# A layer of a hybrid encoder on eight cores: the values of the linear attention with tokens as the stationary side, in two parts of float32r

## The chip, the cores and the metric

The kernel runs on all 8 cores of one Trainium2 chip. Each core takes 128 of the 1024 tokens of a prompt and one of 8 short sample sequences of 16 tokens, and nothing is exchanged between cores. The metric is the device time of the slowest core, in microseconds (us). The engines are named TensorE (PE in the profile), VectorE (DVE), ScalarE (ACT), GpSimd (POOL) and SyncE (SP), which issues the DMA transfers.

## The reference, cut to what matters

Layer norms, the feed-forward part and the forgetting attention (FoX) are not touched by the change; of them it matters only that their steps stand in the same lists of work. The gated linear attention (GLA) has 4 heads with keys of 128 and values of 256 numbers:

```python
proj = x @ w_in                       # split: ... qb, kb (512 each), vb (1024), rb, a1, ga, gb
la = log_sigmoid(a1 @ w_a2 + b_a2) / 16
b = cumsum(la)                        # within a block of 64 tokens
a = einsum('bhtc,bhtsc,bhsc->bhts', q, decay, k)         # decay = exp(b_t - b_s), s <= t
o = a @ v + (q * exp(b)) @ S
S_new = exp(b_last) * S + (k * exp(b_last - b))^T @ v
```

So a core needs the values v = x @ w_vb of its own tokens, and the state S of all tokens before them. S is taken without forming old values: with K the decayed keys of the past tokens, S = (K^T X) w_vb. K^T X is the gathered product, once per head 128 x 1024.

## The kernel before

**Layout and stages.** Activations are held turned: the 128 partitions are a block of features, the columns are tokens. A core has W = 146 own columns (16 of its sample, 2 tokens ahead of its own as a halo, 128 own: slices `SA`, `HA`, `MA`). Weights come in chunks of 128 x 1024 float32 (512 KB) through a ring of 5 slots (`ring`, line 233). SyncE issues load n + 5 when TensorE is done with chunk n (`load`, line 1909). Chunks 0 to 11 are the projections of past and own tokens, 12 to 15 and 16 to 19 are the queries of FoX and GLA (own tokens alone), 20 to 27 the gathered product (`gather`, line 677), 28 to 35 the values (`vb`, line 687), 36 to 43 `rb`, then the gates `ga` and `gb`, the output projections, and the feed-forward part.

**Two kinds of product.** A plain float32 product (`own_chunk`, line 561) goes through the array in four passes, seen in the trace as two records. Where many columns move, the kernel splits both sides into a high part rounded to float32r and the rest, and makes three float32r products of one pass (`split_mm`, line 551: high x high, high x low, low x high). ScalarE makes the high part of a weights chunk (`split`, line 1096, into one of 3 slots), VectorE the low part in place of the raw chunk (`split`, line 1356). Before the change the chunks below 12 and 20 to 27 are split so; the values are not.

**Values and state.** In `vb` chunk c (of 8) has weights as the stationary side: 8 plain products with 146 moving columns give 128 features of the own values, turned; 8 plain products of the gathered product `gt` (stationary, one head's 128 keys) with the chunk's 128 columns give half a head's state `S_p`. Later steps need the values with tokens as partitions, so `v_turn` (line 793) transposes them in TensorE, in slots 23 and 24, and `v_turn_small` (line 800) does it for sample and halo.

**One order for all engines.** `PLAN` is a list of steps, and every engine walks the same list, doing its part of each step and waiting on semaphores; within an engine nothing overtakes. The 44 chunks from 16 (the GLA queries) on are slots 0 to 43: slots 0 to 3 GLA queries, 4 to 11 gather, 12 to 19 values, 20 to 27 `rb`. Behind the chunk of a slot come its extra steps. The FoX attention works in four pairs of heads with four steps each: scores (FS), maxima (FM), spread and sums (FB, FX), output (FP). In FS TensorE makes scores, ScalarE adds biases, and VectorE takes maxima over tiles; in FB TensorE spreads the maxima, VectorE subtracts them (`fox_shift`), ScalarE takes exponentials, and in FX VectorE sums them (`fox_sums`). FP needs the sums. Slots of these steps are set by hand:

```python
        FOX_AT = [(1, 4, 5, 7), (7, 9, 10, 12), (12, 14, 15, 17), (17, 19, 20, 23)]
```

GLA's own part has 7 levels. Level l is `level_log` on VectorE and an exponential on ScalarE (lvA, slot 20 + 2l, but 19 for l = 0), `level_scale` on VectorE (lvB, slot 21 + 2l, for l = 0 in slot 20 behind the first spread), and a product on TensorE with VectorE's masked copy (lvC, slot 22 + 2l). `sample_scores` (SS, line 740) is in slot 23. In a slot FoX steps stand ahead of levels, and these ahead of the sample's steps. PSUM has 8 banks, taken in turn by `take` (line 279) and given back by who reads them last. In slot 12 SyncE also issues loads of two sample caches (512 KB each) and three stores (step "sampin").

Of the kernel before, what the change touches and what calls it, by code (L numbers as in the profile page):

```python
# [25 lines left out]
P = 128  # L26
D = 1024
KT = D // P
# [121 lines left out]
def build(nc, wts, wfa, xnat, xall, xown, pown, params, padm, clf, ck, cv, s0,  # L150
          o_y, o_k, o_v, o_f, o_st, o_ss, o_cv):
    ctx = ExitStack()
    with ctx:
# [31 lines left out]
        def raw(name, *dims):  # L185
# [7 lines left out]
                  ("mx", 2 * QF), ("mt", 8), ("dg", 2 * QF), ("sums", 2 * QF), ("dl", 3 * H_B), ("vb", KT * W))  # L193
# [3 lines left out]
        place(off["vb"], ("low", XC))  # L197
# [4 lines left out]
              ("qs", H_B * W), ("ks", H_B * W))  # L202
# [10 lines left out]
        place(e2, ("gt", KT * 512))  # L213
        e4 = place(e2, ("h", NC_FF * W), ("U", 2 * 2 * WU), ("yc", 2 * 2 * W))
        place(e2, ("vM", 2 * 512), ("vSH", DV), ("ksM", 512), ("ksS", P), ("ksH", P))
        place(e4, ("S_lo", H_B * DV), ("S_f", H_B * DV), ("s0", H_B * DV), ("AT", H_B * P), ("ASH", W), ("AD", H_B * HB), ("rc", QF))
# [29 lines left out]
        vbT = at("vb", KT, W)  # L246
# [11 lines left out]
        gt = at("gt", KT, 512)  # L258
        vM, vSH = at("vM", KT, P), at("vSH", 2, P)
        ksM, ksS, ksH = at("ksM", H_B, P), at("ksS", P), at("ksH", P)  # L260
        S_lo, S_f, rc, half = at("S_lo", H_B, DV), at("S_f", H_B, DV), at("rc", QF), at("S_lo", 2, 4, QF)
# [52 lines left out]
        s_kth = sem("kt_hi_ready")  # L314
# [55 lines left out]
        for j in range(4):  # L370
# [5 lines left out]
            if j == 1:  # L376
                step("decO")
        extra = {}
# [4 lines left out]
        FOX_AT = [(1, 4, 5, 7), (7, 9, 10, 12), (12, 14, 15, 17), (17, 19, 20, 23)]  # L383
# [21 lines left out]
        extra[20].insert(extra[20].index(("FB", 6)) + 1, ("lvB", 0))  # L405
# [3 lines left out]
        extra_at(23, "vT", 0)  # L409
        extra_at(24, "vT", 1)  # L410
# [127 lines left out]
        def _(pe):  # L538
# [148 lines left out]
            def vb(n, c):  # L687

                o = take(pe, "vb", c)
                own_chunk(n, o[:, 0:W], xo).then_inc(filled("vb", c), 1)  # L690
                for k in range(KT if c == 0 else 0):
                    read(pe, "G", k)
                w = weights(n)
                h = slice(c // 2 * DK, (c // 2 + 1) * DK)
                o = take(pe, "S", c)
                for k in range(KT):
                    ins = mm(o[:, 0:P], gt[:, k, h], w[:, k, :], start=(k == 0), stop=(k == KT - 1))  # L697
                done(n, ins, "S", c)
# [94 lines left out]
            def v_turn(g):  # L793
                o = take(pe, "vT", g)
                for c in range(4):
                    read(pe, "vb", 4 * g + c)
                    ins = tr(o[:, c * P:(c + 1) * P], vbT[:, 4 * g + c, MA], ident)
                ins.then_inc(filled("vT", g), 1)

            def v_turn_small():  # L800
                o = take(pe, "vTs")
                for i in range(2):
                    for h in range(H_B):
                        ins = mm(o[32 * h:32 * h + SH, i * P:(i + 1) * P], vbT[:, 2 * h + i, 0:SH], ident, start=True, stop=True)
                ins.then_inc(filled("vTs"), 1)
# [19 lines left out]
            def state_main(g):  # L825
                for i in range(2):
                    read(pe, "vT", i)
# [26 lines left out]
            def gla_out(h):  # L854
                if h == 0:
# [5 lines left out]
                    for c in range(KT):  # L861
                        read(pe, "S", c)
# [132 lines left out]
            for s, *a in PLAN:  # L995
# [16 lines left out]
                elif s == "G":  # L1012
                    gather(*a)
                elif s == "vb":
# [19 lines left out]
                elif s == "vT":  # L1034
                    v_turn(*a)
                elif s == "vTs":
                    v_turn_small()
# [40 lines left out]
        def _(act):  # L1078
# [99 lines left out]
            def vb(n, c):  # L1178
# [162 lines left out]
        def _(dve):  # L1341
# [216 lines left out]
            def state_halo():  # L1558
                dve.wait_ge(s_dlr, 3)
                for c in range(KT):  # L1560
                    read(dve, "S", c)
# [522 lines left out]
```

## Time and profile before

| | |
|---|---|
| median of 3 runs | 553.87 us (553.86 to 554.02) |
| the profiled execution | 554.36 us |
| spans of its cores | 550.3 to 552.4 us |
| TensorE busy | 539.0 us, 98% of the span |
| VectorE, ScalarE, GpSimd busy | 246.5, 197.5, 49.9 us |
| mean granted clock of TensorE | 0.993 to 0.995 of full |
| DMA | 92.43 MB, 167 GB/s on average |

The profile is of one execution, on one of the slowest cores; times of rows count from its start. A row of the timeline has start, duration, engine, line, operation, tile written and read, shape, and how many instructions it merges. A matmul's duration includes the time in which the next ones already run, so the cost of one in a row of many is the distance of starts.

### The profile page before, as it was taken

What the parts mean: (1) busy time and instruction counts of PE and PEld (TensorE: products, weight loads), DVE (VectorE), ACT (ScalarE), POOL (GpSimd) and SP (SyncE); (2) the same over time, 40 slices, a digit from 0 to 9 for tenths busy, and PEclk for the clock granted to TensorE, in tenths of its full rate; (3) what the DMA queues carried; (4) which work ended last, traced back from release to release, by engine and by line L of the source; (5) the groups of instructions that cost most, each with busy time, mean ns of one, the idle gap of its engine ahead of it and who ended that gap; (6) DMA issues with size and microseconds to landing.
All of it is one profiled execution on the core that took longest, in us unless ns stands there. A gap on an engine that the chain in (4) does not pass through costs nothing.

```text
span 552.1 us, 10239 instructions; the slowest of 8 cores (550.3 to 552.4 us)
## 1 busy us (share of the span) xinstructions
PE 539.0 (98%) x4184; PEld 514.2 (93%) x4184; DVE 246.5 (45%) x610; ACT 197.5 (36%) x398; POOL 49.9 (9%) x144
## 2 busy tenths in 40 slices
PE   7999999999999999999999999999999999999992
PEld 4989999999999888899998999998999999999992
DVE  3612504550005557445754416223886666400375
ACT  4543568782137354234323544003300000000454
POOL 0000000000001002000001000011333333210011
PEclk9999999999999999999999999999999999999997
DMA  8951111112125332273555646886788999888741
GB/s 225 311 199 38 39 40 39 39 45 71 38 77 176 103 106 76 80 233 115 168 180 183 198 153 195 265 263 201 223 267 275 286 283 279 272 263 270 249 131 44
DMA packets 26302, 92.43 MB, mean 167 GB/s; under 512 B 2936, under 2 KB 3848, under 8 KB 26128
## 3 DMA queue, kind: packets, MB, share of 16 engines
q1 hardware_dynamic: 26256, 91.79, 53.4%
q8 instruction: 33, 0.54, 0.4%
q14 instruction: 13, 0.11, 0.1%
HBM read 89.44 MB, written 2.34 MB: 166 GB/s over the span
## 4 chain that ended last, share of the span: by engine, by line
PE 96%; DMA 1%; DVE 1%; ACT 1%; SPq 0%; issue 0%; ACTq 0%; DVEq 0%
PE ps L566 42%; PE ps L553 11%; PE ps L554 11%; PE ps L555 11%; PE ps L973 8%; PE ps L697 3%; PE ps L711 1%; PE ps L734 1%; DMA x_raw_raw<-xall 1%; PE ps L877 1%; PE ps L784 1%; PE ps L660 1%; PE ps L574 1%; PE ps L668 1%; ACT sb L1223 0%; PE ps L832 0%
## 5 line engine op out<-in xcount | busy, mean ns | idle before, releaser
L566 PE MATMUL ps<-sb 128*128 128x146 f32 (+1 forms) x1824 | 235.9, 288 | 0.0
L566 PEld LDWEIGHTS ps<-sb 128*128 128x128 f32 x1824 | 230.6, 189 | 1.7 <-issue 1.0
L1088 ACT ACTIVATE sb<-ps 128x146 f32<-128x146 f32 (+6 forms) x134 | 47.6, 380 | 136.3 <-PE ps L555 82.1
L553 PE MATMUL ps<-xp_hi_r,ring_hi_r 128*128 128x348 f32 (+1 forms) x288 | 93.8, 326 | 1.5 <-DVE xp_lo_r L1354 1.0
L554 PE MATMUL ps<-xp_lo_r,ring_hi_r 128*128 128x348 f32 (+1 forms) x288 | 92.7, 322 | 0.0
L555 PE MATMUL ps<-xp_hi_r,ring_lo_r 128*128 128x348 f32 (+1 forms) x288 | 92.7, 322 | 0.0
L1351 DVE SCALAR_TENSOR_TENSOR sb<-sb 128x146 f32<-128x146 f32 (+2 forms) x178 | 59.8, 390 | 42.3 <-ACT sb L1094 39.3
L553 PEld LDWEIGHTS ps<-xp_hi_r,ring_hi_r 128*128 128x128 f32 x288 | 54.3, 188 | 4.2 <-DVE xp_lo_r L1354 3.2
L554 PEld LDWEIGHTS ps<-xp_lo_r,ring_hi_r 128*128 128x128 f32 x288 | 54.4, 189 | 0.1
L555 PEld LDWEIGHTS ps<-xp_hi_r,ring_lo_r 128*128 128x128 f32 x288 | 54.3, 188 | 0.0
L973 PE MATMUL ps<-sb 128*128 128x146 f32 x352 | 44.0, 287 | 0.0
L973 PEld LDWEIGHTS ps<-sb 128*128 128x128 f32 x352 | 43.9, 189 | 0.0
L1229 ACT ACTIVATE sb<-sb 128x146 f32<-128x146 f32 x22 | 7.2, 326 | 78.9 <-DVE sb L1351 78.9
L1351 DVE SCALAR_TENSOR_TENSOR sb<-sb,ps 128x146 f32<-128x146 f32 (+1 forms) x28 | 10.0, 378 | 49.0 <-PE ps L973 35.9
L1215 ACT ACTIVATE sb<-sb 128x146 f32<-128x146 f32 x8 | 3.3, 418 | 79.2 <-DVE sb L1613 79.2
L1354 DVE TENSOR_TENSOR ring_lo_r<-sb,ring_hi_r 128x1024 fp32r<-128x1024 f32 (+2 forms) x22 | 23.2, 1072 | 13.9 <-ACT ring_hi_r L1088 13.7
L1856 POOL TENSOR_SCALAR sb<-sb 128x146 f32<-128x146 f32 x44 | 20.4, 473 | 26.6 <-DVE sb L1679 26.3
L553 PE MATMUL ps<-kt_hi_r,ring_hi_r 128*128 128x512 f32 x56 | 22.7, 405 | 0.0
L1354 DVE TENSOR_TENSOR kt_lo_r<-ps,kt_hi_r 128x512 fp32r<-128x512 f32 x7 | 4.4, 682 | 40.4 <-ACT kt_hi_r L1088 40.4
L554 PE MATMUL ps<-kt_lo_r,ring_hi_r 128*128 128x512 f32 x56 | 22.1, 396 | 0.0
L555 PE MATMUL ps<-kt_hi_r,ring_lo_r 128*128 128x512 f32 x56 | 22.1, 395 | 0.0
L1088 ACT ACTIVATE ring_hi_r<-sb 128x1024 fp32r<-128x1024 f32 (+2 forms) x22 | 20.7, 947 | 2.6 <-DMA sb<-wts 2.1
(193 smaller groups left out, 524.5 us busy)
## 6 DMA issues: line engine op xcount, KB each, us to landing
sb<-wts SPq DMA_DIRECT2D x146, 512.0 KB, 4.8
x_raw_raw<-xall SPq DMA_DIRECT2D x8, 521.0 KB, 10.7
sb<-xnat SPq DMA_DIRECT2D x8, 448.0 KB, 3.3
sb<-params SPq DMA_DIRECT2D x1, 1382.5 KB, 19.8
sb<-wts SPq DMA_DIRECT2D x4, 256.0 KB, 9.2
sb<-xown SPq DMA_DIRECT2D x1, 584.0 KB, 21.1
o_y<-sb SPq DMA_DIRECT2D x4, 146.0 KB
sb<-ck SPq DMA_DIRECT2D x1, 512.0 KB, 7.8
```

The costliest lines, as they stand in the source:

```text
L553: mm(out, w, x, start=first, stop=False)
L554: mm(out, w, y, start=False, stop=False)
L555: return mm(out, l, x, start=False, stop=last)
L566: ins = mm(out, w[:, k0 + k, :], x[:, k, :], start=(k == 0), stop=(k == nk - 1))
L574: ins = mm(o[r:r + FA, 0:c1 - c0], wfat[:, k, :], xpr[k][:, c0:c1], start=(half == 0), stop=(half == 1))
L697: ins = mm(o[:, 0:P], gt[:, k, h], w[:, k, :], start=(k == 0), stop=(k == KT - 1))
L973: ins = mm(dn_bank[out][:, 0:W], w[:, i, :], h_all[:, k, :], start=(k == 0), stop=(k == NC_FF - 1))
L1088: return act.activation(out, in_, ACT.Copy, scale=scale)
L1229: act.activation(y, y, ACT.Gelu_apprx_tanh).then_inc(s_gel, 1)
L1351: return dve.scalar_tensor_tensor(out=out, in0=in0, scalar=scalar, in1=in1, op0=op0, op1=op1)
L1354: return dve.tensor_tensor(out, a, hi.bitcast(F32), ALU.subtract)
L1856: pool.tensor_scalar(y[:, a, :], u[:, a, 0:W], tap(0, a, c), tap(3, a, c), ALU.mult, ALU.add).then_inc(s_cv0, 1)
```

## The change

Own values and state of a head are now computed with tokens (or keys) as the stationary side, 256 value columns moving, all in float32r of two parts and three products. The host lays out the values weights anew: two chunks per head, each holding four blocks of 128 rows with all 256 columns of the head.

- The values chunks 28 to 35 join the split ones. `xo` is split once (step "xosplit", behind the third chunk of the FoX queries, chunk 14), the gathered product is split when it leaves PSUM (ScalarE `gt_hi`, VectorE `gt_lo`).
- A values chunk is 12 + 12 float32r products with 256 moving columns; two chunks complete one head's own values (`vM`, already with tokens as partitions) and state. `v_turn` is gone.
- The 18 rows of sample and halo are done by a new step `vb_small` ("vs") with plain float32 products: 32 stationary columns, so four products stand side by side in column tiles. It reads both raw chunks of a head and so stands two chunks ahead of the head's first, ahead of VectorE's in-place low part. `v_small` adds the four partial sums by a product with stacked identities, in place of `v_turn_small`, in slot 25.
- The two last FoX pairs have other slots, and lvB of level 0 stands ahead of the slot-20 steps.

```diff
-        SPLIT = [n for n in range(NVB) if n < NQA or n >= NG]
+        SPLIT = [n for n in range(NRB) if n < NQA or n >= NG]
...
             lead = LEAD + (NG - LEAD - 1 <= n < NG - 1)
+            if n + lead in range(NVB, NRB, 2):
+                PLAN.append(("vs", n + lead, (n + lead - NVB) // 2))
...
+            if j == 2:
+                step("xosplit")
...
-        FOX_AT = [(1, 4, 5, 7), (7, 9, 10, 12), (12, 14, 15, 17), (17, 19, 20, 23)]
+        FOX_AT = [(1, 4, 5, 7), (7, 9, 10, 12), (13, 16, 17, 19), (19, 22, 23, 26)]
...
-        extra[20].insert(extra[20].index(("FB", 6)) + 1, ("lvB", 0))
+        extra[20].insert(1, ("lvB", 0))
...
-        extra_at(23, "vT", 0)
-        extra_at(24, "vT", 1)
...
+            def vb_small(n, h):
+
+                o = take(pe, "vbs", h)
+                for part in range(2):
+                    w = weights(n + part).rearrange("p (k i) c -> p k (i c)", k=4)
+                    for i in range(4):
+                        ins = mm(o[32 * i:32 * i + 32, 0:DV], xo[:, 4 * part + i, 0:32], w[:, i, :], start=(part == 0), stop=(part == 1))
+                ins.then_inc(filled("vbs", h), 1)
+
+            def vb(n, j):
+
+                h, part = j // 2, j % 2
+                if j == 0:
+                    pe.wait_ge(s_xol, 1)
+                if part == 0:
+                    vb_banks[h] = [take(pe, name, h) for name in ("vbM", "S")]
+                om, os = vb_banks[h]
+                w, l = [a.rearrange("p (k i) c -> p k (i c)", k=4) for a in split_weights(n)]
+                for i in range(4):
+                    k = 4 * part + i
+                    first, last = part == 0 and i == 0, part == 1 and i == 3
+                    mm(om[:, 0:DV], xoh[:, k, MA], w[:, i, :], start=first, stop=False)
+                    mm(om[:, 0:DV], xoh[:, k, MA], l[:, i, :], start=False, stop=False)
+                    ins = mm(om[:, 0:DV], xol[:, k, MA], w[:, i, :], start=False, stop=last)
+                if part:
+                    ins.then_inc(filled("vbM", h), 1)
+                c = slice(h * DK, (h + 1) * DK)
+                for i in range(4):
+                    k = 4 * part + i
+                    if h == 0:
+                        read(pe, "G", k)
+                    first, last = part == 0 and i == 0, part == 1 and i == 3
+                    mm(os[:, 0:DV], gth[:, k, c], w[:, i, :], start=first, stop=False)
+                    mm(os[:, 0:DV], gth[:, k, c], l[:, i, :], start=False, stop=False)
+                    ins = mm(os[:, 0:DV], gtl[:, k, c], w[:, i, :], start=False, stop=last)
+                if part:
+                    done(n, ins, "S", h)
+                else:
+                    ins.then_inc(s_vpart, 1)
+                    chunk_done[n] = (s_vpart, h + 1)
...
             def split(n):
                 i, w, j = n % SLOTS, width(n), SPLIT.index(n)
                 dve.wait_ge(s_wh, j - 1)
+                if n >= NVB:
+
+                    product(dve, "vbs", (n - NVB) // 2)
                 minus(ring_l[i][:, 0:w], ring[:, i, 0:w], ring_h[j % HI_SLOTS][:, 0:w]).then_inc(s_wl, 1)
...
+                elif s == "G":
+                    o = product(dve, "G", a[1])
+                    dve.wait_ge(s_gth, a[1] + 1)
+                    minus(gtl[:, a[1], :], o, gth[:, a[1], :]).then_inc(drained("G", a[1]), 1)
```

## Rows read from the trace of the kernel before

**Rows 1.** The page: busy time of TensorE; the chain that ended last, by engine.

```profile
PE 539.0 (98%) x4184; PEld 514.2 (93%) x4184; DVE 246.5 (45%) x610; ACT 197.5 (36%) x398; POOL 49.9 (9%) x144
PE 96%; DMA 1%; DVE 1%; ACT 1%; SPq 0%; issue 0%; ACTq 0%; DVEq 0%
```

**Rows 2.** Windows: length, busy time by engine (instructions), granted clock, DMA share, GB/s.

```profile
170.00:228.00 58.00, 58.00 (x371) 49.42 (x370) 36.45 (x62) 28.75 (x60) 4.64 (x5) 1.00 0.35 109
228.00:268.00 40.00, 40.00 (x404) 39.16 (x403) 17.97 (x44) 13.42 (x43) 0.00 (x0) 1.00 0.46 148
```

**Rows 3.** Timeline of TensorE: own products of three values chunks' starts, maxima behind.

```profile
235.97 2.26 PE L566 MATMUL ps<-sb 128*128 128x146 f32 x16
...
239.86 2.16 PE L566 MATMUL ps<-sb 128*128 128x146 f32 x16
...
243.64 0.60 PE L719 MATMUL ps<-sb 128*65 128x128 f32 x4
```

**Rows 4.** Timeline of TensorE: sample scores, the two turnings, a head's output.

```profile
279.68 0.69 PE L748 MATMUL ps<-sb 128*32 128x256 f32 x16
280.30 0.66 PE L797 MATMUL ps<-sb 128*128 128x128 f32 x4
...
286.08 0.63 PE L804 MATMUL ps<-sb 128*18 128x128 f32 x16
...
321.99 1.50 PE L877 MATMUL ps<-sb 128*128 128x130 f32 x12
```

**Rows 5.** Timeline of TensorE: float32r products, of 348 and of 512 columns.

```profile
53.51 0.32 PE L553 MATMUL ps<-xp_hi_r,ring_hi_r 128*128 128x348 f32 x1
...
56.38 0.33 PE L553 MATMUL ps<-xp_hi_r,ring_hi_r 128*128 128x348 f32 x1
...
198.00 0.40 PE L555 MATMUL ps<-kt_hi_r,ring_lo_r 128*128 128x512 f32 x1
...
202.91 0.39 PE L555 MATMUL ps<-kt_hi_r,ring_lo_r 128*128 128x512 f32 x1
```

**Rows 6.** The page's groups: VectorE's low parts of weights and turned keys.

```profile
L1354 DVE TENSOR_TENSOR ring_lo_r<-sb,ring_hi_r 128x1024 fp32r<-128x1024 f32 (+2 forms) x22 | 23.2, 1072 | 13.9 <-ACT ring_hi_r L1088 13.7
...
L1354 DVE TENSOR_TENSOR kt_lo_r<-ps,kt_hi_r 128x512 fp32r<-128x512 f32 x7 | 4.4, 682 | 40.4 <-ACT kt_hi_r L1088 40.4
```

**Rows 7.** Timeline: TensorE's spread of the third pair, VectorE's last sum of it.

```profile
247.85 0.61 PE L725 MATMUL ps<-sb 65*128 65x130 f32 x4
...
253.26 0.29 DVE L1432 TENSOR_TENSOR sb<-sb 128x130 f32<-128x130 f32 x1
```

**Rows 8.** Timeline: TensorE's next work after the last scores, VectorE's last maximum.

```profile
260.10 2.26 PE L566 MATMUL ps<-sb 128*128 128x146 f32 x16
...
264.37 0.29 DVE L1432 TENSOR_TENSOR sb<-sb 128x130 f32<-128x130 f32 x1
```

**Rows 9.** Timeline: `level_log`, its exponential on ScalarE, `level_scale`, of level 0.

```profile
269.50 0.41 DVE L1507 TENSOR_TENSOR sb<-sb 128x256 f32<-128x256 f32 x1
...
270.29 0.63 ACT L1185 ACTIVATE sb<-sb 128x512 f32<-128x512 f32 x1 [2.05 <-DVE sb L1508]
...
271.77 0.75 DVE L1516 TENSOR_TENSOR sb<-sb 128x256 f32<-128x256 f32 x2
```

**Rows 10.** DMA: loads 33 (231 to 233), 35 (243 to 245), all of 200:290.

```profile
sb<-wts SPq DMA_DIRECT2D x1, 512.0 KB, 6.2
...
sb<-wts SPq DMA_DIRECT2D x1, 512.0 KB, 3.9
...
DMA to landing us min/median/max: 3.1/3.4/6.4
```

**Rows 11.** TensorE's last matmuls, the window behind them, and its first matmuls.

```profile
542.01 0.66 PE L942 MATMUL ps<-sb 128*128 128x146 f32 x4
...
544.00:546.00 2.00, 0.00 (x0) 0.00 (x0) 1.93 (x5) 0.28 (x1) 1.49 (x2) 0.84 0.00 0
...
L592 PE MATMUL ps<-sb x10: 592/877/1219, 1.4 to 7.7; 128*128 128x512 f32 x10
```

More of the change, by code:

```diff
@@ L685, in gather @@
                 done(n, ins, "G", dc)
[L687 to L698, printed above, removed]
+            vb_banks = {}
@@ L791, in level, with v_small @@
                     ins.then_inc(filled("lvs", l), 1)
[L793 to L800, printed above, removed]
+            def v_small():
                 o = take(pe, "vTs")
-                for i in range(2):
-                    for h in range(H_B):
-                        ins = mm(o[32 * h:32 * h + SH, i * P:(i + 1) * P], vbT[:, 2 * h + i, 0:SH], ident, start=True, stop=True)
+                for h in range(H_B):
+                    read(pe, "vbs", h)
+                    ins = mm(o[32 * h:32 * h + SH, 0:DV], const(C_LEVS + 4 * SH, SH), vq[:, h, :], start=True, stop=True)
                 ins.then_inc(filled("vTs"), 1)
@@ L860, in gla_out @@
                     pe.wait_ge(s_qh, H_B)
-                    for c in range(KT):
-                        read(pe, "S", c)
+                    for g in range(H_B):
+                        read(pe, "S", g)
+                        read(pe, "vbM", g)
                     pe.wait_ge(s_s0, 16)
@@ L1013, in _ @@
                     gather(*a)
+                elif s == "vs":
+                    vb_small(*a)
                 elif s == "vb":
@@ L1033, in _ @@
                     level(*a)
-                elif s == "vT":
-                    v_turn(*a)
                 elif s == "vTs":
-                    v_turn_small()
+                    v_small()
                 elif s == "ksT":
@@ L1559, in state_halo @@
                 dve.wait_ge(s_dlr, 3)
-                for c in range(KT):
-                    read(dve, "S", c)
+                for g in range(H_B):
+                    read(dve, "S", g)
                 for h in range(H_B):
@@ L1893, in _ @@
                 elif s == "A0":
-                    for c in range(KT):
-                        read(pool, "S", c)
+                    for g in range(H_B):
+                        read(pool, "S", g)
                     pool.memset(sb[:, off["AT"]:off["AD"] + H_B * HB], 0.0).then_inc(s_at0, 1)
@@ L1959, in _ @@
                 elif s == "A0":
-                    for c in range(KT):
-                        read(sp, "S", c)
+                    for g in range(H_B):
+                        read(sp, "S", g)
                     sp.dma_start(s0t, s0).then_inc(s_s0, 16)
```

58 lines of the change are left out of this document (39 added, 19 removed).

## The prediction

> **What bounds the kernel now.** I read three things in this order. First the page's busy shares: TensorE is busy for 539.0 of the 552 us, and no other engine for more than 45% [rows 1]. Then the chain that ended last: 96% of it is TensorE [rows 1]. Then the stretches around the change: in 228 to 268 us, the stage of the values, TensorE is busy for all 40 us at full granted clock, VectorE for 18 and ScalarE for 13 [rows 2]. So microseconds taken from TensorE's own list come off the end one for one, until it waits for something. Two questions remain: how much shorter is the list, and which of its waits, all met early today, come late in the new order.
>
> **Values and gathered products today.** One chunk is 16 records of the own product and 16 of the gathered one. Undisturbed it takes 3.78 us (239.86 to 243.64), and a change of the array's tiles ahead of or in it adds 0.10 (235.97 to 239.86 is 3.89) [rows 3]. Eight chunks, four with such a change: 8 x 3.78 + 4 x 0.10 = 30.6 us. The turning of the values (`v_turn`) goes: four records in 0.66 us with the 0.17 that lie beside what follows, so 0.49, twice; `v_turn_small` is 0.63, or 0.6 so reckoned [rows 4]. Removed or replaced: 30.6 + 1.0 + 0.6 = 32.2 us.
>
> **The same work in two parts.** Each chunk becomes 24 float32r products of 256 moving columns. Rows of that kind exist at two other widths. At 512 columns 21 products take 202.91 - 198.00 = 4.91 us, 233.8 ns each; at 348, 348, 346 columns 18 take 56.38 - 53.51 = 2.87, 159.4 ns each [rows 5]. The line through both is 0.452 ns a column plus 2 ns, so 256 columns cost 118 ns. Loading the stationary side must hide under that. Its floor shows where few columns move: twelve records of 130, 16 and 128 columns take 1.50 us, (1.50 - 0.28)/11 = 111 ns each, though the 16-column ones would need next to nothing [rows 4]; so about 111 ns, just under 118. The chunk is 24 x 118 = 2.83 us, eight are 22.6. Seven chunks of the new order stand behind a change of tiles (28, 29, 30, 32, 33, 34, and 26 in the gather stage), 0.7 more: 23.3. Bounds: 109 ns a product if only columns count at the pace of the 146-column records ((2.16 - 0.29)/15 = 125 ns for two passes of 146 is 0.427 a column [rows 3]); 127 ns if the 20 ns by which 512 columns exceed 213 were a fixed cost. That is -1.7 to +1.7 us on 192 products.
>
> **The small rows.** `vb_small` runs twice per head four plain float32 products side by side, 256 columns in four passes: 427 ns if the four column tiles truly overlap. `sample_scores` has that very shape: four such products, then four of 16 columns, in 280.30 - 279.68 = 0.62 us [rows 4], where the four in a row would need 1.7. So they overlap. With 0.10 for the change of tiles a head costs 0.10 + 2 x 0.43 = 0.97, four 3.9 us; bounds 0.85 to 1.25 a head. TensorEngine Tiling (Array Packing) of the Trainium skill, Key Properties, says that a change of the tiling mode drains the engine. Were that the whole modelled tail of a matmul (0.29 us against a step of 0.12) rather than the 0.10 that the rows show, four visits would cost 0.6 us more. `v_small` is one such round: 0.53. TensorE's list thus has 23.3 + 3.9 + 0.5 = 27.7 us where it had 32.2: **4.5 us shorter**.
>
> **The new work of VectorE and ScalarE.** Eight splits of values weights (1.07 us on VectorE each), eight low parts of the gathered product (0.68), one split of `xo` (1168 columns, 1.2 us by the 1024-column row) [rows 6]; ScalarE makes the high parts, of like size, ahead of each. I cost them at nothing: 15 us more of VectorE lie in stretches where it idles for 22 of 58 and 22 of 40 us [rows 2]. The split of a chunk can start when the one three before it is done and has two chunks' time, 5.7 us and more. The worst spot is chunk 32, whose split is queued behind the second pair's score maxima; they end 4.6 us behind the scores of TensorE (264.66 against 260.10 for the last pair [rows 8]), the split 1.1 later, and chunk 32 starts 8 us behind the scores. The low part of the gathered product makes each attention step of VectorE in that stage start up to 0.7 us later; the nearest reader has a 5 us chunk in between. If this cover fails it costs the same 0.7 to 1.1 us.
>
> **Waits that come late.** The attention chains are moved: scores, maxima, spread, output were in slots 12, 14, 15, 17 and 17, 19, 20, 23, and are in 13, 16, 17, 19 and 19, 22, 23, 26.
>
> (a) Second pair. From the start of its spread to the last of its sums are 253.55 - 247.85 = 5.70 us [rows 7]; in the new order 0.46 and two chunks, 6.2 us, lie between spread and output. No wait, by 0.5 us.
>
> (b) First level. VectorE ends the scores of a pair 4.56 us after TensorE (264.66 against 260.10), from the start of `level_log` to ScalarE's exponential are 270.29 - 269.50 = 0.79 us, the exponential takes 0.63, `level_scale` 0.75 [rows 8, 9]: 4.56 + 0.79 + 0.63 + 0.75 = 6.75 with rounding. With scores and `level_log` now both in slot 19, TensorE has three chunks of 2.0 and the maxima, 6.55 us, to fill. Wait 0.2, between 0 and 0.5.
>
> (c) Second level. This is the largest term. Slot 23 now holds spread and sums of the last pair (heads 6 and 7) and behind them in VectorE's list `level_scale` 1, which TensorE's level product in slot 24 needs. VectorE works its list in order: 5.70 + 0.75 + 0.05 = 6.5 us from the start of the spread. TensorE has the spread (0.35), `sample_scores` with its changes of tiles (0.72) and one chunk of 2.1 us: 3.17. Wait **3.3 us**, between 2.9 and 3.8. Today the first `level_scale` is put between the two spreads for this reason (271.77) and two chunks follow. Behind the wait TensorE's queue holds chunk 41 and everything after; ScalarE and VectorE catch up in it, and the next level product comes 7 us later, so it isn't paid twice.
>
> (d) Loads. `vb_small` needs two chunks at once, the second of them one chunk ahead of the ring's habit. Load 33 goes out when chunk 28 is done and is needed one attention output, one chunk and one scores step later, 7.2 us; it took 6.2, as it shares the queues with the two sample caches and three stores [rows 10]. Load 35 goes out when chunk 30 is done and is needed after chunk 31, 2.83 us later. It took 3.9 today, where the median of twenty loads is 3.4 and the least 3.1 [rows 10]; it would go out 11.1 us behind load 33, about as far as today. Wait 3.9 - 2.8 = **1.1 us**, between 0.3 and 3.6 (the longest of the twenty, 6.4). The loads behind it are issued when chunks end and shift with them.
>
> **Sum.** -4.5 + 0.2 + 3.3 + 1.1 = +0.1 us. The profiled execution took 554.36 us (slowest span 552.4), 0.5 above the median of 553.87; a difference of stages carries over, so 553.9 + 0.1 = 554.0 us. What TensorE saves it waits away two stages later. A measurement of this kernel can tell about 0.2%, 1.1 us, from no change.
>
> **Rivals.**
> *Clock* (slower). In wait (c) TensorE stands idle for some 3.1 us. In this trace the granted clock fell once: the last matmul ended at 542.7, and the mean of 544 to 546 is 0.84, so it fell near 545.4, after 2.7 us of idleness [rows 11]. If the wait lowers it to 1.2 GHz on a core that is among the slow ones, the price is what the cold start shows: ten records start between 1.4 and 7.7 us, 6.3 us where nine steps of 427 ns are 3.8, so some 2.4 us lost, with single records of 1219 ns against 592 at the least [rows 11]. 554.0 + 2.4 = 556.4. Against it: the wait is hardly longer than that one idle time; the case decides only if the wait comes out at full size, and the trace has no other fall to read it from.
> *Product pace* (faster). If 256 columns go at 109 ns: 554.0 - 1.7 = 552.3. For it: the plain records' pace; against it: both float32r widths lie on one line that gives 118. TensorE: Matmul & The Clock Gate of the Trainium skill, Back-to-back issue gap, has columns/2.4 + 2.5 ns, 109 ns here; this trace's 233.8 at 512 columns is above the 215.8 of that rule.
> *No level wait* (faster). If `level_scale` 1 is not held behind the sums, 554.0 - 3.3 = 550.7. Against it is only the order of the list, which I see no way around.
> *Loads* (slower). The burst reaches load 35 as it reached 34 (6.4 us) and 33 comes late too: +2.4 + 0.3, 556.7.
> *The tiles don't overlap*: 32 products of 427 ns, 13.7 instead of 3.9 us, 563.8. Against it stands `sample_scores`.
>
> **Chances.** Forecast 0.38; clock 0.18; pace 0.11; no or a much smaller level wait 0.13; loads 0.12; tiles 0.03; 0.05 left, spread as 0.02 faster and 0.03 slower. Faster by over 0.2%: 0.11 + 0.13 + 0.02 = 0.26; within 0.2%: 0.38; slower: 0.18 + 0.12 + 0.03 + 0.03 = 0.36. The range for 8 in 10 goes from half way between the two faster cases, 551.5, to just past the two slower ones, 557.0; that of the forecast alone, by its bounds, is 552.9 to 555.1.
>
> **What would show it.** The starts of 24 products in a chunk: 2.83 us (2.6 for the pace rival). `vb_small`: 0.9 to 1.0 us for 16 records. A wait of TensorE for VectorE ahead of the second level product of about 3.3 us, its releaser `level_scale`; one for a DMA or before `vb_small` of the fourth head of about 1 us; granted clock 1.00 from 228 to 320 us, or 0.5 behind the wait. I am wrong if TensorE is busy throughout (then 551), if the splits hold it up in the gather stage, or if it waits for load 33 too.

## The result, and the profile after

| | before | after |
|---|---|---|
| median of 10 runs | 554.18 us | 555.39 us |
| ratio of the two, 95% interval | | 1.0022 (1.0013 to 1.0031) |
| the profiled execution | 554.36 us | 555.72 us |
| spans of its cores | 550.3 to 552.4 us | 549.1 to 553.8 us |
| mean granted clock by core | 0.993 to 0.995 | 0.989 to 0.996 |

Ratios, here and in the experiments, leave out the executions in which one die ran over 1% longer than the other at a lower clock (one of the ten after took 624.01 us), medians are of all, and group 2 below has no ratios, as all its executions were of that kind.

The kernel became slower by 1.2 us, inside the range, and not by the case forecast. The row of spans has the answer in it: three cores (4, 6 and 7) end between 549.1 and 550.0 us, sooner than the fastest core before, and the other five later than these. Something happens on some cores and not on others, and the metric takes the slowest.

The page of the kernel after: busy time, the chain that ended last, the granted clock in 40 slices; the first two answer to [rows 1]. The last row is the clock of the kernel before.

```profile
PE 538.3 (97%) x4168; PEld 509.5 (92%) x4168; DVE 261.7 (47%) x627; ACT 204.8 (37%) x401; POOL 51.3 (9%) x144
PE 91%; DMA 3%; DVE 3%; ACT 1%; issue 0%; SPq 0%; ACTq 0%; DVEq 0%
PEclk9999999999999999999979999999999999999998
...
PEclk9999999999999999999999999999999999999997
```

TensorE's busy time is hardly less (538.3 against 539.0), VectorE has the 15 us more that were counted, and the clock has one slice of 7 in the middle, which is new. The share of TensorE in the chain fell from 96% to 91%: it now waits. The waits of TensorE on the same core, 0 (what waited, for what, us in total, times, longest):

```profile
PE ps L820 <- DVE sb L1561: 3.0, 1, 3.0
...
PE ps L572 <- DMA sb<-wts: 1.3, 1, 1.3
...
PE ps L701 <- DMA sb<-wts: 0.3, 1, 0.3
```

The first is wait (c) of the prediction: the second level product for `level_scale` 1, 3.0 us, the same on all eight cores. The last is wait (d), load 35 ahead of `vb_small` of the last head: none shown on core 7, 1.0 on core 1, 0.2 to 0.5 on the rest. The 1.3 is a later load (at 437 us), on core 0 (0.5 on core 2, none on the rest); it isn't a wait of the change's stages.

VectorE behind the spread of the last pair, core 0: the subtraction, the last sum, `level_scale` 1.

```profile
273.81 2.38 DVE L1503 TENSOR_TENSOR sb<-sb,ps 128x1040 f32<-128x1040 f32 x2 [0.87 <-PE ps L761]
...
278.78 0.29 DVE L1477 TENSOR_TENSOR sb<-sb 128x130 f32<-128x130 f32 x1
278.99 0.75 DVE L1561 TENSOR_TENSOR sb<-sb 128x256 f32<-128x256 f32 x2
```

TensorE beside it: `sample_scores`, chunk 40, the level product after its wait, chunk 41, `v_small`, chunk 42.

```profile
273.93 0.69 PE L784 MATMUL ps<-sb 128*32 128x256 f32 x16
274.54 2.26 PE L572 MATMUL ps<-sb 128*128 128x146 f32 x16
279.80 1.12 PE L820 MATMUL ps<-sb 128*64 128x64 f32 x16 [3.00 <-DVE sb L1561]
280.85 4.26 PE L572 MATMUL ps<-sb 128*128 128x146 f32 x16
285.04 1.06 PE L834 MATMUL ps<-sb 128*18 128x256 f32 x8
286.03 2.26 PE L572 MATMUL ps<-sb 128*128 128x146 f32 x16
```

The reader should see three things. `level_scale` ends at 279.74 and the product starts at 279.80: the wait is VectorE's list, in order, as reckoned. Chunk 40 is the usual 2.26. And chunk 41, the same work, is 4.26, the level product 1.12 where it takes 0.69 on core 7. The same stretch in windows of 2 us, core 0 (columns as in [rows 2]):

```profile
278.00:280.00 2.00, 0.20 (x4) 0.20 (x6) 1.93 (x6) 0.00 (x0) 0.00 (x0) 0.80 0.68 240
280.00:282.00 2.00, 2.00 (x21) 1.88 (x20) 1.93 (x6) 0.00 (x0) 0.00 (x0) 0.50 0.03 8
282.00:284.00 2.00, 2.00 (x10) 2.00 (x10) 0.95 (x5) 0.95 (x2) 0.00 (x0) 0.50 0.00 0
284.00:286.00 2.00, 2.00 (x13) 0.91 (x12) 0.37 (x2) 0.29 (x1) 0.00 (x0) 0.50 0.00 0
286.00:288.00 2.00, 2.00 (x19) 1.97 (x16) 0.00 (x0) 0.38 (x1) 0.00 (x0) 0.99 0.74 266
```

and on core 7, with the same wait:

```profile
278.00:280.00 2.00, 0.36 (x12) 0.36 (x14) 1.90 (x7) 0.00 (x0) 0.00 (x0) 1.00 0.61 221
280.00:282.00 2.00, 2.00 (x26) 1.93 (x23) 1.77 (x5) 0.16 (x1) 0.00 (x0) 1.00 0.03 8
282.00:284.00 2.00, 2.00 (x21) 1.43 (x20) 1.14 (x4) 1.35 (x4) 0.00 (x0) 1.00 0.24 59
```

On core 0 the clock goes to 0.50, which is the lower level of 1.2 GHz, while TensorE is idle, and stays there until 286. On core 7 it stays at 1.00. Cores 0, 1, 2, 3 and 5 fell; 4, 6 and 7 didn't, and these are the three that end early. TensorE: Matmul & The Clock Gate of the Trainium skill, HAM oscillation, describes matmuls that run cold behind each wait for data. Core 0 agrees with it (0.50 behind a wait of 3.0 us) and core 7 doesn't (1.00 behind the same wait): here the same wait can go either way.

The fall needn't come inside the wait. On core 3 the product starts at 281.13, at full clock, and the clock falls 1.3 us later, with TensorE at work:

```profile
281.00:282.00 1.00, 0.87 (x18) 0.80 (x19) 0.93 (x4) 0.00 (x0) 0.00 (x0) 1.00 0.00 0
282.00:283.00 1.00, 1.00 (x7) 1.00 (x7) 1.00 (x4) 0.00 (x0) 0.00 (x0) 0.71 0.00 0
```

**What one fall costs.** From the second level product to the third TensorE has the same work on every core. Their starts on core 0, then on core 7:

```profile
279.80 1.12 PE L820 MATMUL ps<-sb 128*64 128x64 f32 x16 [3.00 <-DVE sb L1561]
290.28 0.63 PE L820 MATMUL ps<-sb 128*64 128x64 f32 x16
```

```profile
279.64 0.69 PE L820 MATMUL ps<-sb 128*64 128x64 f32 x16 [3.00 <-DVE sb L1561]
287.25 0.64 PE L820 MATMUL ps<-sb 128*64 128x64 f32 x16
```

That is 10.48 and 7.61 us. It is 7.61 on all three cores that didn't fall, and 8.98, 9.22, 9.22 and 9.20 on cores 1, 2, 3 and 5. So a fall cost 2.9 us on core 0 and 1.4 to 1.6 on the other four. The next such distance is 6.01 on all eight: nothing of it comes back later.

**Where 1.4 us come from.** The slowest core before (6) and after (0) can be cut at three marks: the first row of a FoX spread, the first row of the output of GLA, the last matmul.

```profile
191.76 0.61 PE L761 MATMUL ps<-sb 65*128 65x130 f32 x4
...
319.23 0.78 PE L899 MATMUL ps<-sb 18*128 18x146 f32 x16
...
545.03 0.66 PE L971 MATMUL ps<-sb 128*128 128x146 f32 x4
```

Before, these starts are 192.88, 317.84 and 542.01. So the stretches go from 124.96 to 127.47 us (+2.5), the part ahead of them from 192.88 to 191.76 (-1.1), the part behind from 224.17 to 225.80 (+1.6, most of it the load at 437 us), and the end from the last matmul on from 10.4 to 8.8 (-1.6): +1.4, as the spans 552.4 and 553.8 have it. The stretch of the change is the clean measure: before, it is 124.95 or 124.96 on all eight cores. On core 7 it is now 316.21 - 192.02 = 124.19, that is 0.8 shorter; on cores 4 and 6 it is 0.4 and 0.2 shorter, on the five that fell 1.1 to 2.5 longer. The difference between cores 0 and 7 is 3.3 us: 2.9 of the fall and 0.4 of the load.

The 1.6 us at the end aren't an effect of the change's stages. From the issue of the first of the four output stores to the end of the span are 5.9 us on core 6 before and 4.6 on core 0 after; but core 0 had 4.6 before too, and over the cores this piece goes from 4.6 to 6.1 us before and from 4.1 to 5.6 after. The other 0.3 is one step of VectorE ahead of the stores, 1.05 us before and 0.76 after.

### The profile page after: what moved, and what is told of

The parts are those of the page before. It is cut to its first block, busy times and chain, and to the rows that moved or that the text cites. A ratio compares the mean times of both kernels' runs of the same rounds, so it can differ in the third digit from the quotient of the medians.

```text
span 553.8 us, 10233 instructions; the slowest of 8 cores (549.1 to 553.8 us)
## 1 busy us (share of the span) xinstructions
PE 538.3 (97%) x4168; PEld 509.5 (92%) x4168; DVE 261.7 (47%) x627; ACT 204.8 (37%) x401; POOL 51.3 (9%) x144
## 4 chain that ended last, share of the span: by engine, by line
PE 91%; DMA 3%; DVE 3%; ACT 1%; issue 0%; SPq 0%; ACTq 0%; DVEq 0%
PE ps L572 36%; PE ps L559 11%; PE ps L560 11%; PE ps L561 11%; PE ps L1002 8%; DMA sb<-wts 2%; PE ps L747 1%; PE ps L770 1%; DMA x_raw_raw<-xall 1%; PE ps L906 1%; PE ps L820 1%; PE ps L716 1%; PE ps L666 1%; PE ps L580 1%; PE ps L701 1%; PE ps L718 1%
## 5 line engine op out<-in xcount | busy, mean ns | idle before, releaser
L572 PE MATMUL ps<-sb 128*128 128x146 f32 (+1 forms) x1696 | 220.9, 290 | 1.3 <-DMA sb<-wts 1.3
L572 PEld LDWEIGHTS ps<-sb 128*128 128x128 f32 x1696 | 216.0, 191 | 3.8 <-issue 1.6
L1117 ACT ACTIVATE sb<-ps 128x146 f32<-128x146 f32 (+8 forms) x120 | 41.6, 375 | 102.5 <-PE ps L561 60.3
L1002 PEld LDWEIGHTS ps<-sb 128*128 128x128 f32 x352 | 43.9, 189 | 0.0
L1396 DVE TENSOR_TENSOR ring_lo_r<-sb,ring_hi_r 128x1024 fp32r<-128x1024 f32 (+2 forms) x30 | 33.0, 1110 | 16.1 <-ACT ring_hi_r L1117 15.7
L1117 ACT ACTIVATE ring_hi_r<-sb 128x1024 fp32r<-128x1024 f32 (+2 forms) x30 | 29.2, 977 | 5.7 <-PE ps L729 4.0
```

The source lines that it names most:

```text
L572: ins = mm(out, w[:, k0 + k, :], x[:, k, :], start=(k == 0), stop=(k == nk - 1))
L1002: ins = mm(dn_bank[out][:, 0:W], w[:, i, :], h_all[:, k, :], start=(k == 0), stop=(k == NC_FF - 1))
L1117: return act.activation(out, in_, ACT.Copy, scale=scale)
L1396: return dve.tensor_tensor(out, a, hi.bitcast(F32), ALU.subtract)
```

## The experiments

They ran in three groups, each with the kernel before on the same chip. The chips differ from the first: before takes 583, 576 and 580 us there, and every kernel traced there has the granted clock at 0.81 in many stretches from 334 us on (on one die of group 2 from 390 us on), so only numbers within a group are compared. My theory after the result: the list is shorter as reckoned, the level wait takes most of it, and the clock that falls in or behind the wait takes the rest. Rivals: the wait alone does it; the array tiles or the loads do it.

### Group 1: the wait, the clock, the order

Before: 582.82 us. There is something in this number that is not in the others of the group. In 18 of its 22 executions the slowest core is 2 or 3. Without the one of 636.28 us, medians by core are 580.2 and 580.4 us for these two, at a mean clock of 0.936 and 0.937, and 576.9 to 578.1 for the other six, at 0.941 to 0.943; in e1 and e2 cores 2 and 3 have 0.941 or 0.942 like their neighbours. All four ratios of the group came out 0.3 to 0.4% below what was expected, which is about these 2.4 us. No trace of before was kept on this chip, so why its cores 2 and 3 ran lower stays open; group 3 has the fairer ratios.

**e1_scale_first**: `level_scale` 1 between the two spreads of slot 23, as the first one stood before the change.

```diff
+        extra[23].remove(("lvB", 1))
+        extra[23].insert(extra[23].index(("FB", 6)) + 1, ("lvB", 1))
```

> The changed kernel, with one step of its order moved: in slot 23 the level scale of level 1 stands between the two subtractions of the spread maxima (behind that of head 6) instead of behind the sums of heads 6 and 7. Theory (the whole loss is the wait of TensorE for that scale, 3.0 us on every core, and the half clock that it brings on some): TensorE doesn't wait ahead of the second level product, its granted clock stays at 1.00 from 270 to 290 us on all cores, and the time is 555.4 - 3.0 - about 2.5 = 549.9 us, 0.990 to 0.993 of the kernel before. Rival 1 (the clock falls for another reason, such as the denser float32r work): the wait goes and the clock still falls, 552.4. Rival 2 (VectorE's list is full, and the work moved forward only moves the wait to the next level or to the attention output): a wait of 1 to 3 us comes up in slots 24 to 26, 552 to 555.

Measured: 576.47 us, ratio 0.9875 (0.985 to 0.9901) to before, below the 0.990 to 0.993 expected. TensorE doesn't wait for the level on any core, and the clock stays at 1.00 from 270 to 296 us on all eight. What is left is the load, on four of eight cores; on core 3, `vb_small` of the last head:

```profile
248.61 0.64 PE L703 MATMUL ps<-sb 128*32 128x256 f32 x8 [1.03 <-DMA sb<-wts]
```

One step moved in the order turns the change into a gain.

**e2_fill**: the wait is kept, and TensorE is given twelve products of the identity to do in it. They write the bank that the level product overwrites.

```diff
+                o = take(pe, "lv", l)
+                for _ in range(12 if l == 1 else 0):
+                    mm(o[:, 0:P], ident, ident, start=True, stop=True)
...
-                o = take(pe, "lv", l)
```

> The changed kernel, with twelve plain float32 products of 128 columns (the identity with itself, into the bank that the level product then overwrites; about 2.7 us) put ahead of TensorE's wait for the second level's scale. The wait stays as it is; only TensorE isn't idle in it. Theory (idleness in the wait lowers the clock, and that costs the slow cores about 2.5 us beyond the wait): granted clock 1.00 on all cores in 270 to 290 us, slowest core 2 to 3 us faster than in the changed kernel, time 552.4 to 553.2, 0.997 to 0.999 of before. Rival (the clock falls for another reason): clock and time as in the changed kernel, 555.4.

Measured: 580.15 us, 0.9944 (0.9925 to 0.9963), below the 0.997 to 0.999 expected. The wait left is 0.3 us:

```profile
PE ps L822 <- DVE sb L1563: 0.3, 1, 0.3
```

and no core fell. The products of levels 0 and 1 start 9.10 us apart, as in the changed kernel (9.12), and the second and third 7.61 us apart on all eight cores: the wait is there in full, what is gone is the idleness, and the fall with it. In e1 the first of these distances is 6.06, so the wait costs 3.06 us. By time e2 lies 4.0 us above e1 (0.9944 - 0.9875 of 582.8), with an interval of some 2 us.

**e3_order_only**: the kernel before with nothing but the new slots and the new place of lvB 0. All products are the old ones.

```diff
-        FOX_AT = [(1, 4, 5, 7), (7, 9, 10, 12), (12, 14, 15, 17), (17, 19, 20, 23)]
+        FOX_AT = [(1, 4, 5, 7), (7, 9, 10, 12), (13, 16, 17, 19), (19, 22, 23, 26)]
...
-        extra[20].insert(extra[20].index(("FB", 6)) + 1, ("lvB", 0))
+        extra[20].insert(1, ("lvB", 0))
```

> The kernel before, with only the order of the changed one: attention pairs 3 and 4 in slots 13, 16, 17, 19 and 19, 22, 23, 26, and the scale of level 0 ahead of the steps of slot 20. No product is changed. Theory (the wait comes from the order alone): a wait of TensorE for the scale of level 1 of 6.5 - (0.35 + 0.72 + 0.49 + 2.1) = 2.8 us, less by the turning of the values that still stands in slot 23, on every core; the clock falls on some cores; time 554.2 + 2.8 + 0 to 2.5 = 557.0 to 559.5, 1.005 to 1.010 of before. Rival (the wait is due to the splits that VectorE has more in the changed kernel): no wait, 554.2.

Measured: 585.91 us, 1.0036 (1.0012 to 1.0059), below the 1.005 to 1.010 expected. The wait is 2.6 us on every core (one `v_turn` covers some of it), and four of eight fell (0, 2, 6, 7). Core 0, then core 1, which didn't fall:

```profile
283.42 0.69 PE L784 MATMUL ps<-sb 128*64 128x64 f32 x16 [2.60 <-DVE sb L1516]
...
284.56 3.79 PE L566 MATMUL ps<-sb 128*128 128x146 f32 x16
```

```profile
283.83 2.16 PE L566 MATMUL ps<-sb 128*128 128x146 f32 x16
```

So the wait and the fall belong to the order, not to the new products. The time is only 2.1 us more (0.0036 of 582.8), though, where wait and fall on a core make some 4 (2.6 and 1.3 to 1.7). The medians by core say where the rest is: on the six cores other than 2 and 3 this kernel takes 2.9 to 4.2 us more than before, and on cores 2 and 3, whose time before is the raised one, only 2.5 and 2.1.

**e4_earlier_slots**: the changed kernel with the old slots, but for the scores of the third pair, which stay in slot 13.

```diff
-        FOX_AT = [(1, 4, 5, 7), (7, 9, 10, 12), (13, 16, 17, 19), (19, 22, 23, 26)]
+        FOX_AT = [(1, 4, 5, 7), (7, 9, 10, 12), (13, 14, 15, 17), (17, 19, 20, 23)]
...
-        extra[20].insert(1, ("lvB", 0))
+        extra[20].insert(extra[20].index(("FB", 6)) + 1, ("lvB", 0))
```

> The changed kernel with its attention pairs 3 and 4 earlier: slots 13, 14, 15, 17 and 17, 19, 20, 23 (as before but for the scores of pair 3, which stay in 13), and the scale of level 0 again between the two subtractions of slot 20. Theory: the level wait is gone, in its place TensorE waits about 0.6 us for the maxima of pair 3 (4.6 us behind the scores against one product of the small rows and one chunk, 3.9); no fall of the clock; time 555.4 - 3.0 - 2.5 + 0.6 = 550.5, 0.992 to 0.994 of before. Rival (the later slots were needed as the values stage is shorter now): waits of over 2 us at maxima or output of pair 3 or 4, 553 to 556.

Measured: 577.52 us, 0.9896 (0.9865 to 0.9927), below the 0.992 to 0.994 expected. The only new wait is 0.3 us (0.6 expected), and the shorter chunks cover the attention chain even in the old slots. Its six executions fall into two heaps (three at 576.3 to 576.6, three at 578.4 to 579.7); in the upper one cores 2 and 3 have a mean clock of 0.935 to 0.938, in the lower 0.940 to 0.943. In the profiled one, of the upper heap, cores 2 and 3 show a granted clock of 0.81 between 273 and 287 us with TensorE busy throughout; core 2:

```profile
276.00:280.00 4.00, 4.00 (x54) 3.53 (x51) 2.11 (x5) 0.00 (x0) 0.00 (x0) 0.81 0.50 177
```

This is no fall to 1.2 GHz and no wait stands ahead of it. TensorE: Matmul & The Clock Gate of the Trainium skill, Part 1, names a state of 13/16, or 81%, in which a current limit holds a whole die; the figure agrees with the row, but in this stretch only two cores of the die show it, and cores 0 and 1 stand at 1.00. From 340 to 348 us all four have 0.81. Its cause stays open.

### Group 2: how short a wait, and what the loads and the offset do

Before: 576.30 us. No ratios are made here, and I read traces.

**a1_changed**: the changed kernel again, for reference.

> The changed kernel as it is, as the base for the three others of this group. Theory (a wait of 3.0 us ahead of the second level product on every core, and 1.2 GHz for some microseconds behind it on several cores): 1.002 to 1.005 of the kernel before, the wait 3.0 us on all cores, granted clock below 1.00 between 275 and 290 us on three to seven of the eight. Rival (the fall of the clock was an accident of one execution): 1.00 on all cores, 0.998 of before.

Measured: 576.36 us. The wait is 3.0 us on all cores; five fell, but others than in the first execution: 1, 3, 4, 6 and 7.

**e5_scale_and_loads**: e1, and the loads of the sample caches moved from slot 12 to slot 15, away from loads 33 to 35.

```diff
-        extra_at(12, "sampin")
+        extra_at(15, "sampin")
```

> The changed kernel with the level scale moved forward as in the first experiment, and the burst of sample caches and stores three slots later (behind chunk 31 instead of behind chunk 28). Theory (load 33 and 35 are late only as they share the queues with that burst): TensorE waits for no load ahead of the small rows on any core (0.3 to 1.0 us on most cores so far), and the time is 0 to 1 us under that of the first experiment, about 0.986 to 0.992 of before. Rival (load 35 has only one chunk of 2.8 us, and a load takes 3.1 us at the least): a wait of 0.3 us stays on every core, and the gain is under 0.5 us.

Measured: 571.0 us. No level wait, no wait for a load ahead of `vb_small` on any core, no fall. The loads that were late are 34 and 35, which the last `vb_small` reads: they took 5.8 and 3.6 us on core 0 of the changed kernel and 8.1 and 4.3 on core 1, and take 3.1 to 3.6 here (cores 0 and 3). That the burst of the sample caches and stores delays them is shown; whether the end gains is a question for group 3.

**e6_fill_short**: e2 with 4 products in place of 12.

> The changed kernel with four plain float32 products of 128 columns (0.9 us) ahead of the wait for the second level's scale, so that TensorE idles for 2.1 us instead of 3.0. Theory (the clock falls by the length of the idleness): no core or at most two fall, time as with the full filling, 2 us or more under the changed kernel, 0.995 to 0.998 of before. Rival (any idleness at this place lowers it): as many cores fall as in the changed kernel and the time is the same.

Measured: 575.91 us. The idle time is 2.1 us, and still four cores fell (0, 2, 3, 4). Core 0, with the wait:

```profile
PE ps L822 <- DVE sb L1563: 2.1, 1, 2.1
```

```profile
280.00:284.00 4.00, 4.00 (x22) 3.77 (x24) 2.73 (x9) 1.06 (x3) 0.00 (x0) 0.58 0.00 0
```

A third less idleness didn't save the clock, against what was expected (two cores at most): 4 of 8 with 2.1 us, 4 of 8 with 2.6 (e3), 5 of 8 twice with 3.0. The same trace has a fall elsewhere: on core 6 TensorE waits 2.4 us for VectorE at 9 us, and the mean clock of 12 to 14 us is 0.50; on core 4 of b1 a wait of 2.0 us at the same place left it at 1.00.

**e7_aligned**: a look at a small riddle. Own products start every 118 ns, gathered ones every 114 (below). The stationary side of the own ones begins at column 18 of `xo`; here it begins at column 0. The kernel so computes the values of the wrong tokens; the order is e1's.

```diff
-                    mm(om[:, 0:DV], xoh[:, k, MA], w[:, i, :], start=first, stop=False)
+                    mm(om[:, 0:DV], xoh[:, k, 0:P], w[:, i, :], start=first, stop=False)
...
-                    ins = mm(om[:, 0:DV], xol[:, k, MA], w[:, i, :], start=False, stop=last)
+                    ins = mm(om[:, 0:DV], xol[:, k, 0:P], w[:, i, :], start=False, stop=last)
```

> The changed kernel with the level scale moved forward, and the stationary side of the own values taken from columns 0 to 127 of the split activations instead of 18 to 145 (the values of the wrong tokens, at the same cost). It asks why the twelve own products of a chunk step by 117.8 ns and the twelve gathered ones by 113.6. Theory (the start of the stationary operand, 72 bytes into its row, costs 4 ns): both step by 113.6 ns. Rival (the spacing of the operand, 146 columns against 512, or the bank): own products stay at 117.8 ns.

Measured: 571.43 us. The steps are the same (core 4):

```profile
251.16 0.28 PE L718 MATMUL ps<-ring_hi_r,xo_hi_r 128*128 128x256 f32 x1
...
252.22 0.28 PE L729 MATMUL ps<-ring_hi_r,gt_hi_r 128*128 128x256 f32 x1
```

Nine steps in 1.06 us, 118 ns. The offset isn't the cause, and the 4 ns stay unexplained.

### Group 3: the three terms against each other, by time

Before: 579.97 us. Four kernels, so that the terms have ratios of one chip.

> The changed kernel, once more as the base of a group of four on one chip, which takes its loss apart step by step. Theory: 1.002 to 1.004 of the kernel before, three to seven cores under full clock between 276 and 288 us. Rival: no core falls, 0.998.

> The changed kernel with the twelve products that keep TensorE at work in its wait. Against the changed kernel of this group it gives the price of the clock alone. Theory: the slowest core gains what a fallen core loses, 2 to 3 us, 0.4 to 0.5%. Rival (what the other chip showed was its own state there): within 0.1% of the changed kernel.

> The changed kernel with the level scale between the two subtractions. Against the filled one of this group it gives the price of the wait alone. Theory: 3.0 to 3.4 us, 0.6%, under the filled one, 0.989 to 0.993 of the kernel before. Rival (part of the wait comes back at a later level): 1 to 2 us only.

> The same with the burst of caches and stores behind chunk 31. Against the third of this group it gives the price of the late loads. Theory: the slowest core waited 0.5 to 1.0 us for loads 33 and 35 and waits for none now, so 0.1 to 0.2% less, 0.987 to 0.992 of before. Rival (the slowest core isn't one of those that waited, or the burst hits the loads of the next stage): no difference.

| kernel | median us | ratio to before | interval | level wait | cores that fell |
|---|---|---|---|---|---|
| b1_changed | 578.88 | 1.0003 | 0.9987 to 1.0019 | 3.0 | 6 of 8 |
| b2_fill | 577.60 | 0.9974 | 0.9960 to 0.9987 | 0.3 | none |
| b3_scale_first | 573.97 | 0.9919 | 0.9900 to 0.9937 | none | none |
| b4_scale_and_loads | 574.05 | 0.9918 | 0.9895 to 0.9941 | none | none |

One window of 4 us from core 1 of b1_changed, b2_fill and b3_scale_first, in this order:

```profile
280.00:284.00 4.00, 4.00 (x29) 3.88 (x27) 2.87 (x10) 0.95 (x2) 0.00 (x0) 0.50 0.03 11
```

```profile
280.00:284.00 4.00, 4.00 (x35) 3.43 (x36) 2.66 (x9) 1.51 (x4) 0.00 (x0) 1.00 0.20 55
```

```profile
280.00:284.00 4.00, 4.00 (x37) 3.28 (x35) 3.45 (x9) 0.38 (x1) 0.00 (x0) 1.00 0.64 232
```

The changed kernel (b1) can't be told from the one before on this chip (1.0003, where 1.002 to 1.004 was expected and the first chip had 1.0022), though six of its cores fell. From b1 to b2 the clock is given back: 0.0029 of 580 us, 1.7 us (1.3 by the medians; the two intervals just touch). That is less than the 2 to 3 us expected, and what a fall costs on most cores: in the three traces of the changed kernel, 12 of 16 falls made the distance from the second level product to the third 1.4 to 1.7 us longer, and four, which stood at 0.50 for 6 to 7 us, 2.8 to 2.9. From b2 to b3 the wait goes: 0.0055, 3.2 us (3.6 by the medians), for the 3.06 us that it costs by the starts. From b3 to b4 the load waits go from the traces (b3 has them on five cores, 1.1 us on core 1, b4 on none). The ratios are the same, and the intervals of some 0.2% can't show less than 1.1 us. The single times can: both kernels fall into two heaps, as e4 does, and heap for heap b4 is below b3 (573.1 to 573.2 against 573.8 to 574.0; 574.9 to 575.3 against 575.7). So the loads are worth 0.3 to 0.8 us, on few executions; b4's median is no lower as half of its six executions are in the upper heap and two of b3's seven. The best kernel is e1/b3 or b4: 0.992 of before in group 3, and 0.9875 in group 1, where before is 2.4 us high.

## Why the prediction was right or wrong

**The list (-4.5 us): right in its parts, 0.1 to 0.3 too large.** Starts on core 0, of `vb_small` and its first own product, of chunks 30 and 31, of the next `vb_small` with its load wait:

```profile
239.23 1.07 PE L701 MATMUL ps<-sb 128*32 128x256 f32 x16
240.23 0.39 PE L716 MATMUL ps<-ring_hi_r,xo_hi_r 128*128 128x256 f32 x1
...
243.13 0.28 PE L716 MATMUL ps<-ring_hi_r,xo_hi_r 128*128 128x256 f32 x1
...
246.02 0.64 PE L701 MATMUL ps<-sb 128*32 128x256 f32 x8
247.00 0.64 PE L701 MATMUL ps<-sb 128*32 128x256 f32 x8 [0.34 <-DMA sb<-wts]
247.57 0.39 PE L716 MATMUL ps<-ring_hi_r,xo_hi_r 128*128 128x256 f32 x1
...
248.03 0.28 PE L716 MATMUL ps<-ring_hi_r,xo_hi_r 128*128 128x256 f32 x1
...
249.09 0.28 PE L727 MATMUL ps<-ring_hi_r,gt_hi_r 128*128 128x256 f32 x1
...
250.34 0.28 PE L729 MATMUL ps<-ring_hi_r,gt_lo_r 128*128 128x256 f32 x1
```

A chunk with a switch is 243.13 - 240.23 = 2.90 us (forecast 2.93). Own products: nine steps in 1.06 us, 118 ns, exactly the line through [rows 5]. Gathered ones: eleven steps in 1.25 us, 114 ns, and a chunk without a switch 2.78 (forecast 2.83). So the pace rival (109 ns) fell. `vb_small` is 1.00 from its start to the first product, and with the switch before it some 1.05 (forecast 0.97). `v_small` is 0.56 at full clock. By these rows the new list is 8 x 2.78 + 0.8 for the switches + 4.2 + 0.56 = 27.8 us, 4.4 shorter. By the stretch of core 7 it is less: 0.76 us came out with 3.06 of level wait, 0.2 of wait (b) and 0.17 of load in it, so 4.2. The splits never held TensorE up, and the column tiles overlap.

**Wait (b), 0.2 us.** The maxima of the last pair and the first level product, core 0:

```profile
270.02 0.60 PE L755 MATMUL ps<-sb 128*65 128x128 f32 x4
270.68 0.68 PE L820 MATMUL ps<-sb 128*64 128x64 f32 x8
```

The starts are 0.66 apart, of which the four records need 0.35 and the switch 0.1: 0.2, right. Second pair (a): no wait, as said.

**Wait (c), 3.3 us.** 3.0 of idleness in the trace, 3.16 from where chunk 40 would have handed over (276.64) to 279.80, and 3.06 by the distances of starts in the changed kernel and e1 (9.12 and 6.06). Right in mechanism and place, and 0.1 to 0.3 too large.

**Wait (d), 1.1 us.** Right in mechanism, too large for the slowest core. From the start of `vb_small` to the first product behind it are 1.00 us for the first three heads; for the last head it is 247.57 - 246.02 = 1.55 on core 0 and 1.17 to 2.19 on the others, so 0.2 to 1.2 us lost by core and 0.55 on the slowest (the waits of the trace are shorter, as they count from the modelled end of the record ahead). The term set the need of load 35 at the start of `vb_small`; only its second half reads that load, some 0.5 us later.

**The clock: the step that failed.** The forecast took "the wait is hardly longer than that one idle time" of 2.7 us [rows 11] as a reason against the fall and gave the rival 0.18. It happened on 5, 5 and 6 of 8 cores in three profiled executions of the changed kernel, and with 2.6 and 2.1 us of idleness on 4 of 8. Three errors lie in it. One row of a fall shows that it can come within 2.7 us, and doesn't show that it needs them. "The trace has no other fall to read it from" is wrong: each of the eight cores of the kernel before falls behind its last matmul. Core 5:

```profile
541.36 0.66 PE L942 MATMUL ps<-sb 128*128 128x146 f32 x4
...
544.00:546.00 2.00, 0.00 (x0) 0.00 (x0) 1.97 (x6) 0.93 (x3) 0.84 (x2) 0.61 0.00 0
```

By the mean of the window it fell near 544.4, after 2.4 us; the others fell after 2.6, 2.7, 3.1, 3.1, 3.2, 3.2 and 4.8 us. So the trace showed that the fall comes after idle times of very different length, and sooner than 3 us on three cores of eight. And the chance isn't reckoned for the slowest of eight: where each falls in about half of the cases, that none of the slow ones falls is rare.

The price, 2.4 us taken from the cold start, was of the right order: a fall cost 1.4 to 1.6 us on four cores and 2.9 on core 0, the slowest; by time, b1 to b2, 1.3 to 1.7 us of it reach the slowest core.

So: without the fall the change would have been a little faster (core 7: -0.8 us in its stretch; b2: 0.9974), the forecast had +0.1, and with the fall the slowest core has +2.5 in the stretch of the change. That is what the clock rival adds up to as well (0.1 + 2.4), partly by luck, as a load term and a level wait that are too large stand against a fall that is too small. The measured time rose by less, 1.2 us by the medians and 1.4 by the profiled spans, because of parts outside this stretch: core 0 reached it 1.1 us sooner than core 6 did before and had a shorter end, and lost 1.3 to a late load at 437 us. No step foresaw these, and they differ from core to core before the change too, except for the load, which stays open. That the time lies near the forecast of 554.0 is therefore no proof of its case: the case was that no core falls.

## What to carry to other kernels

When steps are moved between slots, read the list of the engine that isn't the bound: a short step (0.75 us here) that the bound needs must stand ahead of a long one (5 us) that it doesn't need yet. An idle time of TensorE of 2 to 3 us can cost twice, once as itself and once as the clock behind it (here on half of the cores or more), so either order it away (e1, 0.992 in group 3) or give TensorE something to do in it (e2, about 1.5 us back). With eight cores and the slowest as metric, weigh an event that strikes a core by chance as one that strikes.

## What the runs showed of the hardware

- The clock fell to 1.2 GHz behind idle times of 3.0, 2.6 and 2.1 us on 16 of 24, 4 of 8 and 4 of 8 cores, on other cores in each execution; in the eight kernels with at most 0.3 us of wait there (e1, e2, e4, e5, e7, b2, b3, b4) on none. In the first execution it stayed down until some 6 us behind the restart on core 0, and about 3 on core 1; on core 3 it fell only 1.3 us behind the restart.
- One such fall cost a core 1.4 to 1.7 us in 12 of 16 cases and 2.8 to 2.9 in four (changed kernel, second to third level product, 7.61 us without a fall).
- 24 float32r products of 256 columns in a chunk: the 12 own ones go at 118 ns, the 12 gathered ones at 114, with the same widths and the same moving side; the start column of the stationary side has no part in it (e7).
- A granted clock of 0.81 stood on cores 2 and 3 for some 14 us with TensorE busy and no wait ahead (e4), and on all cores in later stages of the three groups. It can hold two cores of a die with the other two at 1.00: cores 2 and 3 from 260 to 263 us of e5, cores 6 and 7 from 262 to 265 us of b4.
